# Two-layer hybrid trunk on one core: the second layer's filter spectra made in the first layer's expert stage, and its first two projection tiles multiplied token tile by token tile

## The chip, the cores and the metric

The kernel runs on one core of a Trainium2 chip. The metric is the device time of one execution in microseconds (us). Its engines: PE (TensorE, matrix products; PEld is its weight load), DVE (VectorE), ACT (ScalarE), POOL (GpSimd) and SP (SyncE, which here issues nearly all transfers). SBUF is the on-chip memory, PSUM the eight banks PE writes into, DRAM the memory beside the chip.

## The reference

384 tokens (128 context, 256 latent) pass through two layers. Only what the change touches is shown; attention, convolution and routing are cut.

```python
def hyena_filter_spectrum(L, p):             # depends on the weights alone, not on the tokens
    feats = concatenate([t, cos(ang), -sin(ang)])
    hid = sin(fr * (feats @ hy_w1 + hy_b1))
    hid = sin(fr * (hid @ hy_w2 + hy_b2))
    filt = (hid @ hy_w3).reshape(L, 2, 2, 256) * window
    return rfft(concatenate([filt[:, 0], 0, flipped filt[:, 1]]))

def trunk_layer(x, cond, p, ...):
    h = rms_norm(x) * (1 + sc1) + sh1        # "features"
    u = h @ p['w_in']                        # 1024 x 2816 projection
    y = concat(conformer(u_a), hyena(u_b, spectrum), attention(u_c)) @ p['w_out']
    x = x + g1 * rms_norm(y)
    h = rms_norm(x) * (1 + sc2) + sh2
    y = shared_expert(h) + sum of 8 routed experts of 64
    return x + g2 * rms_norm(y)
```

## The kernel before

Everything is written out by hand: each engine has its own program, in one fixed order, and they meet through semaphores (`pe_u`, `a_spec`, `d_filt` and so on; a name's first letters say which engine raises it). There is no scheduler. A wait holds back all that stands behind it on its engine or queue.

Each of the two layers (`l`) has these stages.

- **Entry.** Three token tiles of 128 are normalised on DVE, turned by PE (`to_features`, 8 transposes a tile), and scaled into `HT` by ACT and DVE (`features`). PE's `features_done(l, 0, 2)` waits for all three.
- **Projection stage.** Tiles of `u` are made in the order `ORDER`. The first two (`u_tile`, full fp32, weights stationary, 384 token columns moving) are followed by eight made from split weights (`u_high`, `u_rest`) and then by the wider token-major pieces. ACT rounds the split weights up (`high`), POOL and DVE take the rest (`low`).
- **The Hyena spectra.** `hidden` (two small products with a sine after each on ACT), `filters` (three token tiles, two products of 512 columns each, times a window on DVE) and `spectra` (three parts, cosine and sine products, copied by ACT into `KS`, a part of the tile `KSYS`). In layer 0 they run ahead of the projections, between the modulation's weight chunks. In layer 1 they stand between the projection tiles: `hidden` after tiles 0 and 1, `filters` after tiles 3 to 5, `spectra` after tiles 6 to 8. `z_turn` closes this part and `z_spectra` uses `KS`.
- **Attention**, `w_out`, routing.
- **Expert stage.** 34 steps `s`, in the order `WIDE`: 30 of two experts and four of one (steps 8, 15, 22 and 29). A step on PE is: eight rounds `k` of `gate_up` into bank 6, the slot list of step `s + 3` into bank 7 (`lists`), the scatter of step `s - 1` into banks 0 to 5, the turn of the activations (`flip`, bank 7), and `down` into banks 6 and 7. ACT copies banks 6 and 7 to `YH`, DVE subtracts to `YL`. SP streams 3 MB of weights an expert through four buffers (`raw`), and waits in `free` until `gate_up` or `down` has let a buffer go; POOL gathers the token rows from `h_rows`.

`KSYS` and `QKV` share their place with the expert stage's tiles, so nothing may be left in them across it. `GROW` holds the gate rows that `residual` (row set 0) and `weigh` (row set 1, at the end of the layer) multiply by. `SCR` is free in the expert stage once routing is done.

## Time and profile before

| | us |
|---|---|
| median of the 3 runs shown | 1668.37 |
| lowest and highest of them | 1667.53, 1670.67 |
| the profiled execution: its own time | 1666.3 |
| its span (first to last instruction) | 1664.5 |

| stage in the profiled execution | from to, us |
|---|---|
| layer 0: entry and its spectra | 0 to 49.8 |
| layer 0: projections up to `z_turn` | 49.8 to 93.7 |
| layer 0: expert steps 1 to 33, last scatter | 342.4 to 838.3 |
| layer 1: entry | 838.3 to 854.5 |
| layer 1: projections up to `z_turn` | 854.5 to 915.3 |

The first table says how far the profiled execution lies from the runs that a measurement compares: 2.1 us below their median. The second says where the stages lie; its times are starts of instructions on PE.

### The profile page before, as it was taken

To read this page: it belongs to the slowest core of one execution; us is meant where nothing else is said; L and a number is where in the kernel's file an instruction comes from. 1 tells how busy PE (TensorE), PEld (TensorE's weight loads), DVE (VectorE), ACT (ScalarE), POOL (GpSimd) and SP (SyncE) were. 2 spreads that over 40 slices of the span, in tenths; PEclk is the share of its full clock that TensorE was granted. 3 is DMA by queue.
4 is the path that set the end of the run, shared out by engine and by line. 5 is a ranking of instruction groups with operands and counts; after the bars stand their busy time and mean duration, and the time that the engine had idled before them with its cause. 6 is when DMAs were issued, how large, how long until landed. Compare 5 with 4: busy or idle time off the path is not lost.

```text
span 1664.5 us, 22820 instructions
## 1 busy us (share of the span) xinstructions
PE 1547.4 (93%) x7880; PEld 792.1 (48%) x7880; DVE 861.8 (52%) x2813; ACT 350.7 (21%) x794; POOL 468.3 (28%) x437
## 2 busy tenths in 40 slices
PE   6999899999998999999979997999999999999996
PEld 2886345434443444444457853463444444444443
DVE  3789664544444444444266986464444344444432
ACT  2521344011111111111153224330111111111111
POOL 0350010333333333333114301113333233333320
PEclk9999999999999999999989999999999999999999
DMA  9422934999999999999732247149999999999993
GB/s 399 157 107 92 378 131 176 414 405 413 413 413 413 414 413 412 413 415 413 292 133 102 101 157 317 77 178 408 398 413 414 413 413 412 415 412 412 414 414 163
DMA packets 82516, 534.83 MB, mean 321 GB/s; under 512 B 15120, under 2 KB 18460, under 8 KB 26336
## 3 DMA queue, kind: packets, MB, share of 16 engines
q1 hardware_dynamic: 69344, 508.13, 75.3%
q0 software_dynamic: 13056, 25.22, 4.1%
q8 instruction: 64, 1.05, 0.3%
q14 instruction: 52, 0.43, 0.1%
HBM read 537.95 MB, written 5.80 MB: 327 GB/s over the span
## 4 chain that ended last, share of the span: by engine, by line
PE 66%; DMA 24%; DVE 5%; SPq 2%; issue 2%; ACT 1%; POOL 0%; DVEq 0%; ACTq 0%
PE PSB L1007 24%; DMA RING<-in_exp_w_up 14%; PE PSB L1020 9%; DMA WB<-in_exp_w_up 8%; PE PSB L914 5%; PE PSB L1054 3%; PE PSB L1055 3%; PE PSB L999 2%; PE PSB L730 2%; DMA RING<-in_wmod 2%; PE PSB L950 1%; PE PSB L977 1%; PE PSB L960 1%; PE PSB L951 1%; PE PSB L976 1%
## 5 line engine op out<-in xcount | busy, mean ns | idle before, releaser
L1007 PE MATMUL PSB<-RING,EX 128*32 128x512 f32 (+2 forms) x1408 | 373.6, 605 | 27.0 <-DMA RING<-in_exp_w_up 15.9
L1007 PE MATMUL PSB<-WB,EX 128*32 128x512 f32 (+2 forms) x1344 | 368.5, 594 | 21.0 <-DMA WB<-in_exp_w_up 10.7
L604 POOL DMA_INDIRECT XG<-h_rows,IDX x272 | 279.4, 1027 | 141.4 <-issue 72.9
L613 POOL TENSOR_SCALAR SCAT<-CST,LSTT 128x384 fp32r<-128x384 f32 x68 | 84.9, 1249 | 562.1 <-DVE IDX L1928 520.4
L1020 PE MATMUL PSB<-RING,AT 128*32 128x512 f32 (+2 forms) x752 | 212.5, 599 | 0.0
L1007 PEld LDWEIGHTS PSB<-RING,EX 128*32 128x32 f32 (+2 forms) x1408 | 115.2, 126 | 182.4 <-issue 182.2
L1007 PEld LDWEIGHTS PSB<-WB,EX 128*32 128x32 f32 (+2 forms) x1344 | 113.7, 126 | 174.0 <-issue 174.0
L2005 DVE TENSOR_TENSOR YL<-PSB,YH 128x512 fp32r<-128x512 f32 x136 | 94.1, 692 | 191.0 <-ACT YH L1488 191.0
L1020 PE MATMUL PSB<-WB,AT 128*32 128x512 f32 (+2 forms) x672 | 189.1, 597 | 0.0
L1920 DVE COPY LCOL<-PSB 128x6 f32<-128x6 f32 x68 | 11.2, 165 | 335.8 <-PE PSB L1038 287.1
L1054 PE MATMUL PSB<-YH,SCAT 128*128 128x512 f32 x408 | 171.7, 421 | 2.8 <-DVE YL L2005 2.8
L1928 DVE TENSOR_SCALAR IDX<-LCOL 32x1 int32<-32x1 f32 x1088 | 157.3, 145 | 31.8
L1055 PE MATMUL PSB<-YL,SCAT 128*128 128x512 f32 x408 | 160.9, 394 | 0.0
L1488 ACT ACTIVATE YH<-PSB 128x512 fp32r<-128x512 f32 x136 | 81.2, 597 | 241.4 <-PE PSB L1020 241.4
L1481 ACT ACTIVATE SGM<-PSB 128x256 f32<-128x256 f32 x68 | 26.1, 383 | 498.3 <-PE PSB L1007 498.3
L596 POOL TENSOR_TENSOR ST<-ST,HALF 128x1 f32<-128x1 f32 x48 | 29.8, 621 | 261.9 <-DVE ST L2310 108.2
L1020 PEld LDWEIGHTS PSB<-RING,AT 128*32 128x32 f32 (+2 forms) x752 | 60.9, 129 | 81.6 <-issue 81.3
L1054 PEld LDWEIGHTS PSB<-YH,SCAT 128*128 128x128 f32 x408 | 77.6, 190 | 21.3 <-issue 4.9
L914 PE MATMUL PSB<-RING,YT 128*128 128x512 f32 x192 | 87.0, 603 | 0.0
L1020 PEld LDWEIGHTS PSB<-WB,AT 128*32 128x32 f32 (+2 forms) x672 | 51.9, 126 | 69.2 <-issue 68.9
L1977 DVE STREAM_TRANSPOSE EX<-XG 128x1024 f32<-128x1024 f32 x68 | 84.1, 1237 | 1.0 <-DMA XG<-h_rows,IDX 0.9
L2124 DVE SCALAR_TENSOR_TENSOR CA<-CB,PR,CA 128x399 f32<-128x399 f32 x120 | 83.4, 769 | 0.1
(314 smaller groups left out, 1966.0 us busy)
## 6 DMA issues: line engine op xcount, KB each, us to landing
RING<-in_exp_w_gate SPq DMA_DIRECT2D x64, 1024.0 KB, 14.7
RING<-in_exp_w_up SPq DMA_DIRECT2D x64, 1024.0 KB, 18.9
WB<-in_exp_w_gate SPq DMA_DIRECT2D x64, 1024.0 KB, 15.4
WB<-in_exp_w_up SPq DMA_DIRECT2D x64, 1024.0 KB, 19.1
RING<-in_exp_w_down SPq DMA_DIRECT2D x64, 1024.0 KB, 18.7
WB<-in_exp_w_down SPq DMA_DIRECT2D x64, 1024.0 KB, 19.1
RING<-in_wmod SPq DMA_DIRECT2D x16, 2048.0 KB, 11.7
KSYS<-in_wmod SPq DMA_DIRECT2D x8, 2048.0 KB, 10.5
```

Of the source, the lines that this page charges most:

```text
L604: pool.indirect_dma_start(XG[:, s % 2, g * 256:(g + 1) * 256], None, h_quarters, bass.IndirectOffsetOnAxis(ap=IDX[:, s, g:g + 1], axis=0), ...
L613: nc.gpsimd.tensor_scalar(SCAT[:, s % 2, :], cst("iota"), LSTT[:, s:s + 1], None, ALU.is_equal).then_inc(p_scat, 1)
L914: mm = nc.tensor.matmul(PS[YB[0][t] + hf][:, :], YT[:, f, t * P:(t + 1) * P], w[:, f, :], start=(f == 0), stop=(f == 7))
L1007: mm = nc.tensor.matmul(dst[s0:s0 + w, :].rearrange("p (w f) -> p w f", w=2), e(k, s0, w), rawgu[n % NBUF][:, k], start=(k == 0), stop=(k ...
L1020: mm = nc.tensor.matmul(dst[s0:s0 + w, :], a[:, j, s0:s0 + w], rawdn[n % NBUF][:, hf, j], start=(j == 0), stop=(j == 1))
L1054: nc.tensor.matmul(PS[piece][:, :], w, YHb[s % 2][:, cols], start=False, stop=False, skip_group_check=True)
L1055: mm = nc.tensor.matmul(PS[piece][:, :], w, YLb[s % 2][:, cols], start=False, stop=True, skip_group_check=True)
L1488: sc.activation(YHb[s % 2][:, hf * 512:(hf + 1) * 512], PS[6 + hf][:, :], ACT.Copy).then_inc(a_yh, 1)
L1928: v.tensor_scalar(IDX[32 * r:32 * r + 32, s, g:g + 1], LCOL[32 * g:32 * g + 32, 4:5], 4.0, 4.0 * NONE + r, ALU.mult, ALU.add).then_inc(d_l ...
L1977: v.transpose(EX2[:, s % 2].rearrange("p k (g j) -> p g k j", g=4), XG[:, s % 2, :].rearrange("p (g k j) -> p g k j", g=4, k=KD)).then_inc ...
L2005: v.tensor_tensor(YLb[s % 2][:, hf * 512:(hf + 1) * 512], PS[6 + hf][:, :], YHb[s % 2][:, hf * 512:(hf + 1) * 512].bitcast(F32), ALU.subtr ...
L2124: sig(v.scalar_tensor_tensor(out=CA[:, c, :], in0=src, scalar=cw[:, c, w:w + 1], in1=CA[:, c, :], op0=ALU.mult, op1=ALU.add), d_cv)
```

## The change

Layer 1's filter spectra leave its projection stage and are made in layer 0's expert stage, one small piece a step, in 14 of the 34 steps. PE multiplies each piece into bank 7 in the middle of `gate_up` (after round 3) and waits, ahead of `lists`, until DVE or ACT has read it. The pieces live in places that are free there: `GROW` (hidden values and the filters), `SCR` (the products with the window, then the finished spectra) and an unused strip (`EHID2`). The three finished parts are parked in DRAM (`ks_rows`, 512 KB each) by SP behind the weights of steps 16, 25 and 31, and read back into `KSYS` (1.5 MB) at the start of layer 1. Since `GROW` is taken, layer 0's second gate rows (1 MB) are read after the last expert's weights, and no longer ahead of the last `h_rows`.

Layer 1's first two projection tiles go to banks 6 and 7 and are multiplied a token tile at a time (`u_begin`), each as soon as that tile's features are there. Two semaphores of DVE's (`d_rt`, `d_res`) and one (`d_sort`) become one, `d_step`; the many lines that only rename them are left out below.

```diff
-            sb("unused1", [P, (NT - 2) * DM - 5 * P], c=me)
+            EHID2 = sb("EHID2", [P, (NT - 2) * DM - 5 * P], c=me)[0:64, :]
...
+        EWIN = (SCR[:, 0:512], SCR[:, 512:1024])
+        EARLY_HID = {6: 0, 8: 1}
+        EARLY_FILT = {10: (0, 0), 11: (0, 1), 17: (1, 0), 18: (1, 1), 19: (2, 0), 20: (2, 1)}
+        EARLY_SPEC = {12: (0, 0), 13: (0, 1), 21: (1, 0), 22: (1, 1), 27: (2, 0), 28: (2, 1)}
+        SPEC_OUT = {16: 0, 25: 1, 31: 2}
...
+        def UB(l, i):
+            return 6 + i if l > 0 and i < 2 else 3 + i % 3
...
                 if l > 0:
+                    sp.wait_ge(ks_out, 16 * NT)
+                    sp.dma_start(KSYS[:, 0:NT * 1024].rearrange("p (q n) -> p q n", q=NT), ks_rows.rearrange("q p n -> p q n")).then_inc(ks_in, 16)
                     sp.wait_ge(d_x, 6 * l)
...
-                    if t == 2:
+                    if t == 2 and l + 1 == DEPTH:
                         sp.wait_ge(d_x, 6 * l + 3)
                         gate_rows_in(l, 1)
...
+                    if s in SPEC_OUT and l + 1 < DEPTH:
+                        q = SPEC_OUT[s]
+                        sp.wait_ge(a_spec, 6 * (l + 1) + 2 * q + 2)
+                        sp.dma_start(ks_rows[q], SCR[:, 0:1024]).then_inc(ks_out, 16)
+                if l + 1 < DEPTH:
+                    gate_rows_in(l, 1)
...
+            def u_begin(l, t):
+                features_done(l, 0, t)
+                for i in range(2):
...
+                    for k in range(KD):
+                        mm = nc.tensor.matmul(PS[UB(l, i)][:, t * P:(t + 1) * P], w[:, k, :], HT[:, k, t * P:(t + 1) * P],
+                                              start=(k == 0), stop=(k == KD - 1))
+                    if t == 2:
+                        mm.then_inc(pe_u, 1)
...
+                    if l + 1 < DEPTH and k == 3 and (s in EARLY_HID or s in EARLY_FILT or s in EARLY_SPEC):
+                        pe.wait_ge(d_yl, 2 * (NU * l + s))
+                        early(l + 1, s)
                 mm.then_inc(pe_gu, 1)
+                if l + 1 < DEPTH:
+                    early_read(l + 1, s)
...
+                elif s in EARLY_SPEC:
+                    q, part = EARLY_SPEC[s]
+                    pe.wait_ge(d_filt, K_FILT * l + (4 if q == 0 else K_FILT))
+                    f = EFA if part == 0 else EFB
+                    if q == 0:
+                        mm = nc.tensor.matmul(PS[7][:, :], cst("cf1" if part == 0 else "sf1"), f[0], start=True, stop=True)
+                    else:
+                        w = cst("cf2" if part == 0 else "sf2").rearrange("p (t f) -> p t f", t=2)
+                        for t in range(2):
+                            mm = nc.tensor.matmul(PS[7][:, :], w[:, t, (q - 1) * P:q * P], f[1 + t], start=(t == 0), stop=(t == 1))
+                    mm.then_inc(pe_spec, 1)
...
+                    for t in range(NT):
+                        u_begin(l, t)
...
                 for i in range(10):
+                    if l > 0 and i < 2:
+                        continue
...
-                    if l > 0 and i < 2:
-                        hidden(l, i)
-                    if l > 0 and 3 <= i < 6:
-                        filters(l, i - 3)
-                    if l > 0 and 6 <= i < 9:
-                        spectra(l, i - 6)
...
+                    if l + 1 < DEPTH and s in EARLY_SPEC:
+                        q, part = EARLY_SPEC[s]
+                        act.wait_ge(pe_spec, NT * (l + 1) + 2 * q + part + 1)
+                        if part == 0:
+                            act.wait_ge(ks_out, 16 * q)
+                        own.sig(sc.activation(EWIN[part], PS[7][:, :], ACT.Copy), a_spec)
                     act.wait_ge(pe_gu, NU * l + s + 1)
...
+                    if l + 1 < DEPTH:
+                        early(l + 1, s)
                     if s + 3 < NU:
                         list_out(l, s + 3)
```

The last two lines are DVE's: there `early` reads bank 7 (the argument of the sine, or the filter times the window) between the turn of the gathered rows and `list_out`. ACT takes the sine at the end of steps 6 and 8, behind the copies to `YH`.

**PE, step 22 of layer 0's expert stage** (one expert; `L1007`/`L1044` is `gate_up`, `L1038`/`L1075` `lists`, `L1054`, `L1055`/`L1091`, `L1092` the scatter). Before:

```order
L1020 MATMUL PSB<-WB,AT 64x512
L1007 MATMUL PSB<-WB,EX 128x512 x8
L1038 MATMUL PSB<-WS,ONEHOT 128x6 x3
L1054 MATMUL PSB<-YH,SCAT 128x512
L1055 MATMUL PSB<-YL,SCAT 128x512
```

And of the change:

```order
L1057 MATMUL PSB<-WB,AT 64x512
L1044 MATMUL PSB<-WB,EX 128x512 x4
L1172 MATMUL PSB<-GROW,CST 128x512 x2
L1044 MATMUL PSB<-WB,EX 128x512 x4
L1075 MATMUL PSB<-WS,ONEHOT 128x6 x3
L1091 MATMUL PSB<-YH,SCAT 128x512
```

The two products of a spectrum (`L1172`) now cut `gate_up` in two, and `lists` behind it writes the same bank 7.

**PE, the start of layer 1's projection stage** (`L870`/`L893` is `to_features`, `L994` `u_tile`, `L741` and `L744` `hidden`, `L950`, `L951`/`L973`, `L974` `u_high`). Before:

```order
L870 MATMUL PSB<-CST,YT 128x128 x24
L994 MATMUL PSB<-HT,RING 128x384 x8
L741 MATMUL PSB<-PR 64x384
L994 MATMUL PSB<-HT,RING 128x384 x8
L744 MATMUL PSB<-CO,PR 64x384
L950 MATMUL PSB<-HTH,GROWH 128x384
L951 MATMUL PSB<-HTH,RINGL 128x384
```

And of the change:

```order
L1270 REGISTER_ALU
L1270 COMPARE_AND_BRANCH
L1269 UNCONDITIONAL_BRANCH
L893 MATMUL PSB<-CST,YT 128x128 x24
L1016 MATMUL PSB<-HT,RING 128x128 x48
L973 MATMUL PSB<-HTH,GROWH 128x384
L974 MATMUL PSB<-HTH,RINGL 128x384
```

Sixteen products of 384 columns have become 48 of 128 (`u_begin`), and `hidden` is gone from between them.

**SP's queue, the end of layer 0's expert stage.** Before:

```order
L548 DMA RING<-in_exp_w_gate 128x2048
L549 DMA RING<-in_exp_w_up 128x2048
L560 DMA WB<-in_exp_w_down 128x2048 [waits pe_dn]
L560 DMA RING<-in_exp_w_down 128x2048 [waits pe_dn]
L335 TENSOR_LOAD NRD [waits d_nrd,pe_dn]
```

And of the change:

```order
L565 DMA RING<-in_exp_w_gate 128x2048
L566 DMA RING<-in_exp_w_up 128x2048
L577 DMA WB<-in_exp_w_down 128x2048 [waits pe_dn]
L577 DMA RING<-in_exp_w_down 128x2048 [waits pe_dn]
L466 DMA GROW<-g_rows 128x2048
L345 TENSOR_LOAD NRD [waits d_nrd,pe_dn]
```

The gate rows are read behind the last weights, with no wait of their own.

## Rows read from the trace of the kernel before

**Rows 1.** Windows: span, busy us by engine, granted clock, DMA share, GB/s

```profile
350.00:352.00 2.00, 2.00 (x11) 1.64 (x11) 1.78 (x10) 0.00 (x0) 0.00 (x0) 1.00 0.85 270
352.00:820.00 468.00, 444.30 (x2382) 199.66 (x2381) 201.78 (x800) 62.37 (x127) 163.19 (x152) 0.99 1.01 413
820.00:838.00 18.00, 16.48 (x73) 8.29 (x74) 3.24 (x8) 1.96 (x4) 0.00 (x0) 1.00 0.05 18
852.00:853.00 1.00, 1.00 (x7) 0.84 (x5) 0.77 (x3) 0.88 (x4) 0.00 (x0) 0.69 0.68 262
```

**Rows 2.** Waits, 340 to 840 us: who for whom, us, times, longest

```profile
PE PSB L1007 <- DMA RING<-in_exp_w_up: 12.8, 8, 2.8
PE PSB L1007 <- DMA WB<-in_exp_w_up: 11.0, 7, 2.2
```

**Rows 3.** Timeline of PE, expert steps 27, 32, 33: start, us; idle before in brackets

```profile
732.70 8.78 PE L1007 MATMUL PSB<-RING,EX 128*64 128x512 f32 x32 [2.50 <-DMA RING<-in_exp_w_up]
...
805.26 0.61 PE L1007 MATMUL PSB<-RING,EX 128*64 128x512 f32 x1 [0.90 <-DMA WB<-in_exp_w_up]
...
820.10 0.61 PE L1007 MATMUL PSB<-WB,EX 128*64 128x512 f32 x1 [0.96 <-DMA RING<-in_exp_w_up]
```

**Rows 4.** Timeline of PE, projection stages of layer 0 and layer 1

```profile
49.83 10.59 PE L994 MATMUL PSB<-HT,RING 128*128 128x384 f32 x32 [1.27 <-ACT HT L1391]
...
93.71 0.82 PE L787 MATMUL PSB<-CST,CO 128*128 128x128 f32 x6
...
854.54 5.40 PE L994 MATMUL PSB<-HT,RING 128*128 128x384 f32 x16 [1.51 <-ACT HT L1391]
859.87 0.85 PE L741 MATMUL PSB<-PR 17*64 17x384 f32 x2
...
875.33 1.99 PE L753 MATMUL PSB<-PR,CO 64*128 64x512 f32 x4
...
894.14 1.88 PE L769 MATMUL PSB<-QKV,CST 128*128 128x512 f32 x4
...
900.09 3.59 PE L773 MATMUL PSB<-QKV,CST 128*128 128x512 f32 x8
...
915.29 0.81 PE L787 MATMUL PSB<-CST,CO 128*128 128x128 f32 x6
```

**Rows 5.** Timelines of PE and ACT, layer 1's entry

```profile
849.40 3.63 PE L870 MATMUL PSB<-CST,YT 128*128 128x128 f32 x16 [0.49 <-DVE YT L1722]
...
849.49 4.50 ACT L1391 ACTIVATE HT<-PSB,MODC,ASC 128x128 f32<-128x128 f32 x12
```

**Rows 6.** Timeline of PE: fp32 products of 128 columns, then of 256

```profile
119.55 0.60 PE L813 MATMUL PSB<-CST,KSYS 128*128 128x128 f32 x4
119.99 1.89 PE L818 MATMUL PSB<-CST,KSYS 128*128 128x256 f32 x8
```

**Rows 7.** Timeline of PE: the convolution's mean, layer 0 and layer 1

```profile
170.99 1.56 PE L826 MATMUL PSB<-CB,CST 128*128 128x384 f32 x4 [0.26 <-ACT QKV L1575]
...
992.57 1.56 PE L826 MATMUL PSB<-CB,CST 128*128 128x384 f32 x4 [0.27 <-ACT QKV L1575]
```

**Rows 8.** Timeline of SP's queue: last expert load, next layer's first loads

```profile
804.83 0.38 SPq L560 DMA_DIRECT2D RING<-in_exp_w_down  x1
838.57 1.29 SPq L446 DMA_DIRECT2D RING<-in_wfm  x3
```

**Rows 9.** Transfers by line: count, KB each, median us from issue to landing

```profile
out_os<-X SPq DMA_DIRECT2D x2, 512.0 KB, 2.6
```

**Rows 10.** Timelines of DVE and ACT, expert step 13

```profile
528.52 0.17 DVE L1920 COPY LCOL<-PSB 128x6 f32<-128x6 f32 x1 [6.39 <-PE PSB L1038]
...
528.09 0.38 ACT L1481 ACTIVATE SGM<-PSB 128x256 f32<-128x256 f32 x1 [8.37 <-PE PSB L1007]
```

**Rows 11.** Timelines of ACT and DVE, layer 1: rounded features, split weights

```profile
856.67 2.93 ACT L1619 ACTIVATE HTH<-HT 128x1024 fp32r<-128x1024 f32 x3
...
856.87 1.23 DVE L2156 TENSOR_TENSOR RINGL<-RING,GROWH 128x1024 fp32r<-128x1024 f32 x1 [0.73 <-ACT GROWH L1559]
```

More of the change, by code:

```diff
@@ L2199, in _ @@
                 if l == 0:
+                    sines()
                     scalars()
@@ L2228, in _ @@
                 low(l, 0)
-                if l > 0:
-                    hidden(l, 0)
                 low_tokens(l)
                 low(l, 1)
-                if l > 0:
-                    hidden(l, 1)
-                    for t in range(NT):
-                        filters(l, t)
                 dve.wait_ge(const_in, 32)
```

199 lines of the change are left out of this document (130 added, 69 removed).

## The prediction

> **What bounds the kernel now.** I read the chain of work that ended last to find the stages, then windows and waits for the expert stage of layer 0, then PE's timeline across both layers' projection stages, because the change takes work out of one and puts it into the other.
>
> In the expert stage the transfers set the pace. From 352 to 820 us the sixteen DMA engines are busy all the time, at 413 GB/s, and PE is not: 444.3 of 468 us [rows 1]. The reader is to see what PE's idle time is: 15 waits, 23.8 us in all, each ahead of `gate_up` and each for a weight load [rows 2]. The last two steps still wait, 0.90 and 0.96 us [rows 3], so the stage ends when the last load has come, plus one step. A step costs PE 13.9 us of its own (820.10 - 0.96 - 805.26) [rows 3]. But a step of one expert costs PE as much and the DMA half, so PE falls behind at steps 8, 15, 22 and 29 and catches up between them: the slack is real, and uneven.
>
> In the projection stage PE sets the pace. Layer 0 goes from its first projection product (49.83) to `z_turn` (93.71) in 43.88 us, layer 1 from 854.54 to 915.29 in 60.75 [rows 4]. It is the same work but for the spectra. From `z_turn` to the convolution's mean both layers take the same time, 77.28 us (170.99 - 93.71, 992.57 - 915.29) [rows 4, 7]. So layer 0 shows what layer 1 does without the spectra.
>
> **1. The spectra leave layer 1: -16.9 us.** The difference of the two stages is 60.75 - 43.88 = 16.87. Its parts agree: `hidden` twice 0.85, `filters` three times 1.99, `spectra` 1.88 and twice 3.59, 16.7 together [rows 4]. DVE's and ACT's shares leave with it. No other limit comes into sight, since in layer 0 the same split of weights on ACT, POOL and DVE keeps PE fed at that pace. The bounds: all 16.9, or, if something in layer 1 that layer 0 lacks holds PE, half of it. What layer 1 has and layer 0 lacks is the read-back of 1.5 MB, 3.8 us of DMA at 413 GB/s [rows 1]. It stands in SP's queue behind the three loads issued at 838.57 [rows 8], and `z_spectra` wants it only after `z_turn`, today at 915.29 [rows 4]; I take nothing for it.
>
> **2. The token-tile products: -1.5 us.** Today PE stands idle 1.51 us between the last transposes (849.40 + 3.63 = 853.0) and its first product at 854.54 [rows 4, 5]: it waits for ACT, which scales the three tiles one after another from 849.49 to 853.99 [rows 5]. Token tiles 0 and 1 are ready before PE has turned tile 2, so `u_begin` can run from 853.0 and tile 2's part finds its features done. Do smaller products cost more? Four products of 128 columns start 0.44 us apart from what follows (119.99 - 119.55), 0.11 us each [rows 6]; an instruction of 384 columns takes 10.59 / 32 = 0.33 [rows 4]. 96 times 0.11 is 10.6, against 10.6: nothing. The clock is back by then: 0.69 is the mean of the window 852 to 853 [rows 1], so it rises from 1.2 to 2.4 GHz within it, and the present first product runs 16 instructions in 5.40 us [rows 4], the pace of layer 0. If it were at 1.2 GHz through the first token tile, 32 instructions would cost 0.11 more each, 3.5 us; bounds -1.5 and +2. What is late next? `u_high` needs the rounded features (856.67 + 2.93 = 859.6) and the first low weights (856.87 + 1.23 = 858.1) [rows 11], both ahead of the end of `u_begin` at about 863.5.
>
> **3. The expert stage gets longer: +4.3 us.** Two things come in. The DMA gets three stores of 524,288 bytes, 1.27 us each at 413 GB/s [rows 1], all queued ahead of the weights of steps 17, 26 and 32: +3.8 us on a queue that has no gap. PE gets the same 16.7 us of products, in 14 steps.
>
> Does PE's slack hold them? Through step 26 it does, with each wait shrinking: the additions of 0.85 to 1.8 us a step meet waits that add up to 23.8 us [rows 2]. The tail decides, since its waits are small. Step 27 starts when its load comes, 2.54 us later than now because two stores are ahead of it: 735.24. Its present start follows a wait of 2.50 us, and its `gate_up` is slow, 8.78 us: from there to step 32 the five steps take 71.7 us (804.36 - 732.70), where five times 13.9 is 69.5 [rows 3]. I take it that nothing of that changes. Steps 27 and 28 each get a two-token-tile spectrum, 3.59 / 2 = 1.8 us [rows 4]. From there PE waits for nothing until step 32, which it now reaches at 805.26 - 0.90; it will reach it at 804.36 + 2.54 + 3.6 = 810.5. The load is there at 805.26 + 3.81 = 809.1. So PE, not the DMA, is late by then. One step on, PE is ready at 810.5 + 13.9 = 824.4 and the load lands at 820.10 + 3.81 = 823.9 [rows 3]. The stage ends 4.3 us later (824.4 - 820.1), of which 3.8 are the stores and the rest PE's.
>
> Inside a step the new hand-overs cost nothing if DVE and ACT are free when bank 7 fills. They are: in the `gate_up` of step 13 DVE stands idle 6.39 us and ACT 8.37 [rows 10]. The product comes after half of `gate_up`, and what follows on DVE is at most four operations, of 384 or 512 columns, where one of 1024 takes 1.23 us [rows 11]: about 2.5 us, in the second half of an idle time of 6.39. Without that cover each of the 14 steps would be longer by what is left over. Queued behind PE's new wait are `lists`, the scatter and `flip`; behind DVE's wait for the product, `list_out` and the activations.
>
> The stores' price has no row of its own. Below, it is nothing; above, the issue-to-landing time of 512 KB to DRAM with an empty queue, 2.6 us [rows 9], three times 7.8. I take 3.8, since in this stage transfers follow each other without gaps and only a mover's time counts. PE's share lies between nothing and all 16.7.
>
> The Trainium skill has a rule against this step. "DMA: Bandwidth & Descriptors", section "Anatomy of one DMA — SWDGE (gpsimd) path", gives a transfer a fixed part of about 2.0 us, mostly the wait for the write's receipt, and bytes over 436 GB/s: 3.2 us for each store by my estimate, 9.6 for three where the sum has 3.8. It speaks of completion, and the queue here shows transfers back to back at 413 GB/s.
>
> **4. The gate rows move: 0.** Behind the last weights they take 1 MB / 413 GB/s = 2.5 us. The last load is issued at 804.83 [rows 8], and from 820 to 838 the DMA engines are nearly empty, share 0.05 [rows 1]; the rows are wanted after 838.57. Leaving their old place frees 2.5 us ahead of the first weights, but the stream runs dry at 350 to 352 us (270 GB/s, share 0.85) [rows 1], where it waits for PE to free a buffer, so a head start is lost there. Bounds: -2.5 to +2.5.
>
> **The sum.** -16.9 - 1.5 + 4.3 = -14.1 us. From the profiled execution's 1666.3 that makes 1652.2. The runs' median lies 2.1 us above that execution, and a measurement is a median: 1654.3, so **1654 us**. What a measurement of this kernel can tell from no change is about 0.2%, 3.3 us.
>
> **Rivals.**
>
> *A. The stores or PE cost more than their share.* Each store holds the queue until its bytes are confirmed, for the 2.6 us of [rows 9]: 7.8 for three, 4.0 more than I have: 1658. The same price if PE is later by 0.3 us a step than I think, because the products break the stream of `gate_up`. For it: the tail has under 1 us to give. Against it: 1 MB loads follow each other at 413 GB/s [rows 1]. The Trainium skill's page named above would make this rival 1660, with its 9.6 us.
>
> *B. The stage absorbs more.* The wait ahead of step 27 shrinks enough that PE's slow `gate_up` does not come, 2.2 us (71.7 - 69.5) [rows 3], and the DMA's head start of 2.5 us is not lost at the dry place, so that neither holds the other: 1654 - 2.2 - 2.5 = 1649.
>
> *C. Half the gain in layer 1 is lost* to a new limit (split weights on POOL, or loads that the read-back pushes): 1654 + 8.4 = 1662. Layer 0's stage speaks against it.
>
> *D. Slower than before.* PE's new wait ahead of `lists` ends late, because DVE reads bank 7 only after the turn of the next step's gathered rows, which waits for POOL's gather and for DMA that the stores delay. The wait then stands on PE in all 14 steps and nothing is absorbed. The stage already has 3.8 from the stores and would have all 16.7 of the products, 20.5 against the 18.4 gained; at a stall of 0.5 us a step, 7 more: 1668.4 - 18.4 + 27.5 = 1677.5. It decides from 0.1 us of stall a step, once all of the products are exposed. DVE's idle 6.39 us in `gate_up` [rows 10] speaks against it.
>
> *E. It does nothing:* the same exposure without a stall, +2.1: 1670.
>
> **Chances.** The forecast 0.65 (1651 to 1657), A 0.12, B 0.09, C 0.06, D 0.04, E 0.04. Faster by over 0.2%: 0.92; within: 0.04; slower: 0.04. For the range I leave out D and E and most of C, and reach just below B and above A: 1648 to 1661.
>
> **What would show it.** PE's first projection product of layer 1 right behind the last transposes, with no wait for ACT; then 44 us to `z_turn` less the early start; layer 0's last `gate_up` about 4 us later than 820.1, with PE's waits for weights down from 23.8 to some 10 us; no wait of PE's for DVE or ACT ahead of `lists`. The forecast is wrong if PE waits at `lists` in the 14 steps, if the DMA's rate falls where the stores lie, or if PE waits inside layer 1's projections for low weights.

## The result, and the profile after

The changed kernel takes 1649.59 us, the median of 4 executions (1646.94 to 1654.17). The kernel before takes 1669.52 beside it (4 executions, 1667.53 to 1671.24). The ratio is 0.9888, 95% interval 0.9869 to 0.9906: 1.1% faster, 19.9 us between the medians. The forecast was 1654, in a range of 1648 to 1661. The time lies in the range, near its lower end, below the 1651 to 1657 that the forecast gave the best chance, and the gain is larger than the 14.1 us of the sum. The two profiled executions stand 16.3 us apart (1666.3 and 1649.99; spans 1664.5 and 1648.2).

The expert stage of layer 0 first. Windows of the changed kernel: stretch, its length, busy time of PE, PE's weight loads, DVE, ACT and POOL, granted clock, DMA share, GB/s.

```profile
350.00:352.00 2.00, 2.00 (x12) 1.60 (x10) 1.69 (x12) 0.38 (x1) 0.00 (x0) 1.00 0.85 291
352.00:820.00 468.00, 456.87 (x2405) 198.70 (x2405) 212.59 (x816) 70.96 (x138) 162.86 (x152) 1.00 1.01 413
820.00:838.00 18.00, 16.23 (x74) 6.68 (x70) 3.13 (x6) 3.15 (x6) 0.17 (x1) 1.00 0.31 130
850.00:858.00 8.00, 7.35 (x32) 6.59 (x33) 6.78 (x17) 6.81 (x18) 2.14 (x8) 0.50 1.00 421
858.00:860.00 2.00, 2.00 (x17) 2.00 (x16) 0.87 (x4) 1.84 (x4) 0.00 (x0) 0.81 1.02 410
```

Against [rows 1], the DMA engines' rate is the same 413 GB/s, and PE is busy 12.6 us longer in the same 468 us. The stores did not lower the stream's rate; PE filled its idle time. The waits of PE, 340 to 840 us (who for whom, us in total, times, longest), say the same against [rows 2]: 23.8 us have become 12.1.

```profile
PE PSB L1044 <- DMA RING<-in_exp_w_up: 6.3, 7, 1.6
PE PSB L1044 <- DMA WB<-in_exp_w_up: 5.8, 6, 1.6
```

PE's timeline in step 27, which has an early product, and at the start of steps 32 and 33 (start, us, idle time before in brackets):

```profile
734.65 3.65 PE L1044 MATMUL PSB<-RING,EX 128*64 128x512 f32 x16 [1.59 <-DMA RING<-in_exp_w_up]
738.24 1.98 PE L1172 MATMUL PSB<-GROW,CST 128*128 128x512 f32 x4
...
740.15 3.65 PE L1044 MATMUL PSB<-RING,EX 128*64 128x512 f32 x16
743.74 0.50 PE L1075 MATMUL PSB<-WS,ONEHOT 128*128 128x6 f32 x3
...
744.41 0.40 PE L1092 MATMUL PSB<-YL,SCAT 128*128 128x512 f32 x1
744.65 0.40 PE L1091 MATMUL PSB<-YH,SCAT 128*128 128x512 f32 x1
...
808.49 0.59 PE L1044 MATMUL PSB<-RING,EX 128*64 128x512 f32 x1
...
823.30 0.61 PE L1044 MATMUL PSB<-WB,EX 128*64 128x512 f32 x1 [0.96 <-DMA RING<-in_exp_w_up]
```

The product (L1172) lies between the two halves of `gate_up` (L1044), and `lists` (L1075) follows with no idle time before it. In the whole stage PE waits for DVE once, 1.4 us at a scatter product and the same in both kernels, and never for ACT. Step 27's `gate_up` runs at its normal pace, 3.65 us a half, where [rows 3] had 8.78 for the whole behind a wait of 2.50. Step 32 no longer waits, step 33 does.

What made that `gate_up` slow in the kernel before is the granted clock, at 1.2 GHz (0.50) for most of this window of it:

```profile
732.70:736.00 3.30, 3.30 (x10) 1.38 (x12) 0.55 (x1) 0.00 (x0) 0.52 (x1) 0.57 1.00 391
```

In the changed kernel it is 1.00 from 734.65 to 742 us, behind a wait of 1.59. The stage ends 3.2 us later by the clock of the trace (823.30 against 820.10), 3.9 us later counted from its first `gate_up`.

PE's timeline at layer 1's entry, and at `z_turn` and the convolution's mean, against [rows 4, 5, 7]:

```profile
850.16 1.97 PE L893 MATMUL PSB<-CST,YT 128*128 128x128 f32 x8 [8.39 <-DVE YT L1807]
852.62 3.91 PE L893 MATMUL PSB<-CST,YT 128*128 128x128 f32 x16 [0.49 <-DVE YT L1807]
856.32 12.04 PE L1016 MATMUL PSB<-HT,RING 128*128 128x128 f32 x96
868.12 0.42 PE L973 MATMUL PSB<-HTH,GROWH 128*128 128x384 f32 x1
...
901.66 0.81 PE L810 MATMUL PSB<-CST,CO 128*128 128x128 f32 x6
...
978.94 1.24 PE L849 MATMUL PSB<-CB,CST 128*128 128x384 f32 x3 [0.26 <-ACT QKV L1664]
```

ACT scales the tiles' features beside it:

```profile
852.71 4.50 ACT L1469 ACTIVATE HT<-PSB,MODC,ASC 128x128 f32<-128x128 f32 x12
```

The 96 token-tile products (L1016) stand right behind the last transposes, without the wait of 1.51 us that stood there, while ACT still scales until 857.2. But they take 12.04 us, not 10.6: by the windows above the granted clock is at 1.2 GHz (0.50) from 850 to 858, and PE had stood idle for 8.39 us before the first transposes. From the end of these products to `z_turn` it is 33.3 us, as in layer 0 [rows 4]. The stage from the first transposes to `z_turn` is down from 68.36 to 51.50 us, and from there to the convolution's mean it is 77.28 us in both kernels.

One stretch that no step of the forecast speaks of is shorter too: from `z_turn` of layer 1 to the first `gate_up` of its expert stage it takes 180.08 us instead of 182.74. The code there is the same.

### The profile page after: what moved, and what is told of

The parts are those of the page before. It is cut to its first block, busy times and chain, and to the rows that moved or that the text cites. A ratio compares the mean times of both kernels' runs of the same rounds, so it can differ in the third digit from the quotient of the medians.

```text
span 1648.2 us, 22973 instructions
## 1 busy us (share of the span) xinstructions
PE 1546.5 (94%) x7944; PEld 789.8 (48%) x7944; DVE 868.6 (53%) x2813; ACT 356.0 (22%) x799; POOL 465.5 (28%) x437
## 4 chain that ended last, share of the span: by engine, by line
PE 67%; DMA 23%; DVE 6%; issue 2%; SPq 2%; ACT 1%; POOL 0%; DVEq 0%; ACTq 0%
PE PSB L1044 24%; DMA RING<-in_exp_w_up 16%; PE PSB L1057 9%; DMA WB<-in_exp_w_up 5%; PE PSB L937 5%; PE PSB L1091 3%; PE PSB L1092 3%; PE PSB L1036 3%; PE PSB L753 1%; DMA RING<-in_wmod 1%; PE PSB L974 1%; PE PSB L1000 1%; PE PSB L983 1%; PE PSB L973 1%; PE PSB L999 1%
## 5 line engine op out<-in xcount | busy, mean ns | idle before, releaser
L1044 PE MATMUL PSB<-RING,EX 128*32 128x512 f32 (+2 forms) x1408 | 373.9, 602 | 19.6 <-DMA RING<-in_exp_w_up 11.4
L1044 PE MATMUL PSB<-WB,EX 128*32 128x512 f32 (+2 forms) x1344 | 370.4, 594 | 16.5 <-DMA WB<-in_exp_w_up 8.7
L1044 PEld LDWEIGHTS PSB<-RING,EX 128*32 128x32 f32 (+2 forms) x1408 | 112.5, 126 | 176.5 <-issue 176.3
L1044 PEld LDWEIGHTS PSB<-WB,EX 128*32 128x32 f32 (+2 forms) x1344 | 111.8, 126 | 171.6 <-issue 171.6
L1091 PE MATMUL PSB<-YH,SCAT 128*128 128x512 f32 x408 | 171.7, 421 | 2.8 <-DVE YL L2118 2.8
L1092 PE MATMUL PSB<-YL,SCAT 128*128 128x512 f32 x408 | 161.1, 395 | 0.0
L1091 PEld LDWEIGHTS PSB<-YH,SCAT 128*128 128x128 f32 x408 | 77.6, 190 | 21.2 <-issue 4.9
## 6 DMA issues: line engine op xcount, KB each, us to landing
WB<-in_exp_w_gate SPq DMA_DIRECT2D x64, 1024.0 KB, 14.1
```

The source lines that it names most:

```text
L1044: mm = nc.tensor.matmul(dst[s0:s0 + w, :].rearrange("p (w f) -> p w f", w=2), e(k, s0, w), rawgu[n % NBUF][:, k], start=(k == 0), stop=(k ...
L1091: nc.tensor.matmul(PS[piece][:, :], w, YHb[s % 2][:, cols], start=False, stop=False, skip_group_check=True)
L1092: mm = nc.tensor.matmul(PS[piece][:, :], w, YLb[s % 2][:, cols], start=False, stop=True, skip_group_check=True)
```

## The experiments

The table puts the runs together, as parts of their profiled executions. "Stage 0" is from the first to the last `gate_up` of layer 0's expert stage, "entry" from the first transposes of layer 1 to its `z_turn`, "attention 1" from there to layer 1's first `gate_up`, with the mean granted clock of that stretch.

| kernel | stage 0 | entry | attention 1 (clock) | median, us |
|---|---|---|---|---|
| before | 528.27 | 68.36 | 182.74 (0.97) | 1669.52 |
| before, again | 529.24 | 68.62 | 183.38 (0.95) | 1667.83 (one) |
| before, token tiles alone | 528.07 | 67.98 | 181.39 (0.97) | 1666.13 |
| changed | 532.16 | 51.50 | 180.08 (0.98) | 1649.59 |
| changed, again | 532.77 | 50.47 | 180.76 (0.97) | 1650.51 |
| whole tiles | 532.56 | 51.07 | 181.63 (0.98) | 1655.07 |
| no stores | 528.33 | 50.08 | 183.85 (0.96) | 1648.52 |
| 30 products at the entry | 532.87 | 48.35 | 182.55 (0.97) | 1666.81 |
| 8 products at the entry | 533.03 | 49.58 | 180.09 (0.98) | 1652.89 |
| 8 products, whole tiles | 531.22 | 51.64 | 183.06 (0.96) | 1652.75 |
| 8 products, and in attention | 531.12 | 50.15 | 184.17 (0.96) | 1653.46 |
| products doubled | 534.92 | 50.20 | 184.18 (0.95) | 1657.50 |
| two stores late | 530.78 | 51.32 | 179.80 (0.98) | 1648.04 |
| three stores late | 529.28 | 50.49 | 180.88 (0.97) | 1649.77 |

The medians are of 5 or 6 executions (4 for the first rows of the two kernels, 12 for token tiles alone and for the 30 products), the kernel before beside them between 1667.4 and 1668.0. Stage 0 scatters: seven profiles share the changed kernel's code there (changed twice, whole tiles, and the four with 30 or 8 products), and they take 531.12 to 533.03 us; three share the code before, 528.07 to 529.24. Layer 1's expert stage takes 536.2 to 537.0 us from first to last `gate_up` in all fourteen, so it gives nothing and takes nothing.

**Whole tiles: the change without its token-tile products.**

```diff
-            return 6 + i if l > 0 and i < 2 else 3 + i % 3
+            return 3 + i % 3
...
-                    for t in range(NT):
-                        u_begin(l, t)
...
-                    if l > 0 and i < 2:
-                        continue
```

> The changed kernel without its token-tile products: the spectra are made early as in the change, but the first two projection tiles of layer 1 are multiplied as whole tiles after all three token tiles. By the forecast's step 2 this is 1.5 us slower than the changed kernel (1651.1 against its median of 1649.6), and PE waits about 1.5 us between the last transposes and its first product. The rival, from the trace of the changed kernel, where the granted clock stays at 0.50 until 858 us and the 96 small products take 12.04 us: what the early start saves the low clock takes back, so the two kernels agree within 0.5 us and z_turn of layer 1 stands within 0.5 us of where it stands now relative to the first transposes (51.5 us after them).

Its entry takes 51.07 us against 51.50: by the number the rival, not the forecast's 1.5 us. PE waits for ACT again (start, us, idle before):

```profile
857.51 1.97 PE L893 MATMUL PSB<-CST,YT 128*128 128x128 f32 x8 [8.40 <-DVE YT L1803]
859.97 3.09 PE L893 MATMUL PSB<-CST,YT 128*128 128x128 f32 x16 [0.49 <-DVE YT L1803]
864.73 7.66 PE L1031 MATMUL PSB<-HT,RING 128*128 128x384 f32 x23 [1.66 <-ACT HT L1465]
```

But the two executions differ in the clock too. The 16 transposes take 3.09 us here and 3.91 in the changed kernel, so the clock came back earlier in this run, and the comparison is not of the token tiles alone. From the first product to `z_turn` it takes 43.85 us (51.07 + 857.51 - 864.73), where layer 0 takes 43.88 [rows 4].

The median is 1655.07, 5.5 us above the changed kernel's. The profiled execution, the slowest of the six (1658.55), is already 4.1 us late at layer 0's first transposes (43.42 against 39.35), ahead of anything that the edit touches, and its attention of layer 0 takes 2.7 us longer. Why the other five (1651.91 to 1656.60) lie high as well, no trace shows.

**Token tiles alone: the kernel before with `u_begin`.**

```diff
...
+                    u_begin(l, 0)
+                    hidden(l, 0)
+                    u_begin(l, 1)
+                    u_begin(l, 2)
...
```

> The kernel before with the token-tile products alone; the spectra stay in layer 1's projection stage, the first of their products between the token tiles. By the forecast's step 2 it is 1.5 us faster than the kernel before; by the rival (the low clock takes the early start back) it is within 0.5 us of it. In both cases the stage from the first transposes of layer 1 to z_turn shows it, 68.4 us in the kernel before: 66.9 by the forecast, 67.9 to 68.9 by the rival.

The entry takes 67.98 us where the two profiles of the kernel before have 68.36 and 68.62, and the ratio of the times is 0.9993 (0.9979 to 1.0007). That is 0.4 to 0.6 us, the rival's number, but not the rival's reason (PE's timeline):

```profile
853.47 3.74 PE L997 MATMUL PSB<-HT,RING 128*128 128x128 f32 x32
...
866.17 0.83 PE L748 MATMUL PSB<-CO,PR 64*64 64x384 f32 x2 [0.84 <-ACT CO L1553]
```

The products start 6.03 us behind the first transposes (847.44), where the kernel before takes 7.61 (854.54 - 846.93), and the granted clock is 1.00 from 853.4 on. The low clock takes nothing back from them. What the early start gains is lost behind them, 0.84 us of it in a new wait for ACT's sine, ahead of `hidden`'s second product.

**No stores.**

```diff
...
-                        sp.dma_start(ks_rows[q], SCR[:, 0:1024]).then_inc(ks_out, 16)
...
```

The waits for these stores go with them, and layer 1's convolution does without its spectra, as the expectation says.

> The changed kernel without its three stores of 512 KB; the read-back takes as many bytes of an expert's weights instead, so that layer 1's convolution is computed with these for its spectra. By the sum (1.27 us each at 413 GB/s) the last gate_up of layer 0's expert stage starts 3.8 us earlier, 819.5 instead of 823.3, and the kernel gains 3.8 us. If each store costs 3.2 us of queue, the fixed 2.0 us of the Trainium skill's page and its bytes, it is 9.6 us. If instead PE is the limit once the stores are gone, only PE's waits in the tail are to be had: 0.96 us ahead of the last step, so about 1 us.

Stage 0 takes 528.33 us, 3.8 and 4.4 us less than in the two profiles of the changed kernel, and 2.8 to 4.7 less than in the seven with its stage. That is 0.9 to 1.6 us a store, about the sum's price of 1.27, and not 9.6 for three. It is also the time of the kernel before, so with no stores all of the products, 17.5 us of PE's time in this trace, cost the stage nothing. How close that is, PE's timeline at steps 27 and 33 shows:

```profile
733.25 3.65 PE L1043 MATMUL PSB<-RING,EX 128*64 128x512 f32 x16 [1.22 <-DMA RING<-in_exp_w_up]
...
820.79 0.59 PE L1043 MATMUL PSB<-WB,EX 128*64 128x512 f32 x1
```

Behind step 27's first product PE waits for no load any more; these 87.54 us are PE's own. The seven profiles with the stores take 88.60 to 88.65 there, with a wait ahead of step 33. The entry takes 50.08 us here, because the clock is back early: in this run it is at 1.00 when the token-tile products begin, and they take 10.88 us.

```profile
847.50:853.40 5.90, 5.32 (x24) 4.56 (x25) 5.25 (x12) 4.76 (x13) 2.14 (x8) 0.52 1.00 426
853.40:856.00 2.60, 2.60 (x26) 2.60 (x25) 2.03 (x8) 2.57 (x6) 0.00 (x0) 1.00 1.01 408
```

**30 products at the entry, to keep PE busy.**

```diff
+                    for j in range(30):
+                        nc.tensor.matmul(PS[7][:, :], ident, cst("win0")[:, 0:512], start=True, stop=True)
```

> The changed kernel with 30 products of the identity and a constant, 512 columns each, into a free bank while PE waits for the first transposes of layer 1 (8.39 us of idle time; 30 products at 0.23 us are 6.9 us). If the low clock is what makes the first transposes (24 in about 5.9 us) and the token-tile products (12.04 us) slow, and it is low because PE stood idle, then the granted clock is 1.0 from 850 to 859 us, the token-tile products take 10.6 us, the transposes half, and the kernel gains 1.5 to 3.4 us, the less the more the scaling of the features on ACT holds PE. If the clock falls for another reason, nothing changes.

The products were dearer than expected, and hold the transposes up by 17.5 us (PE's timeline):

```profile
841.84 26.00 PE L1318 MATMUL PSB<-CST 128*128 128x512 f32 x60
867.67 1.95 PE L893 MATMUL PSB<-CST,YT 128*128 128x128 f32 x16
870.84 1.16 PE L893 MATMUL PSB<-CST,YT 128*128 128x128 f32 x8 [1.23 <-DVE YT L1809]
871.84 10.88 PE L1016 MATMUL PSB<-HT,RING 128*128 128x128 f32 x96
```

So the kernel is slow, but the question is answered for this run: the granted clock is 1.00 (2.4 GHz) from 842 to 885 us, 16 transposes take 1.95 us instead of 3.91, the 96 products 10.88 instead of 12.04, and the entry 48.35 instead of 51.50 us. With PE kept busy, the low clock did not come.

**8 products at the entry.**

```diff
+                    for j in range(8):
+                        nc.tensor.matmul(PS[7][:, :], ident, cst("win0")[:, 0:512], start=True, stop=True)
```

> The changed kernel with 8 products of the identity and a constant, 512 columns each, in PE's idle time ahead of the first transposes of layer 1. In the run with 30 of them each took 0.87 us (26.00 / 30), not 0.23, which held the transposes up by 17.5 us; 8 take 6.9 us of the 8.39. From the first transposes to z_turn that run needed 48.35 us at a granted clock of 1.0, against 51.50 in the changed kernel. If the low clock there comes from PE's idle time, the stage again takes 48.4 to 49.5 us with the first transposes where they are now, 850 us, and the kernel gains 2 to 3 us; if the features then wait for DVE and ACT instead, it gains nothing.

Now the products fit into the idle time, and the windows show the clock at 1.00 throughout:

```profile
842.00:850.00 8.00, 7.60 (x21) 3.33 (x19) 6.27 (x5) 5.71 (x13) 3.05 (x4) 1.00 0.80 304
850.00:856.00 6.00, 2.89 (x21) 2.52 (x22) 5.28 (x11) 4.94 (x14) 2.23 (x9) 1.00 1.03 438
856.00:868.00 12.00, 12.00 (x107) 12.00 (x106) 8.62 (x17) 9.30 (x18) 0.00 (x0) 1.00 0.43 173
```

The entry takes 49.58 us, 1 to 2 us less than in the changed kernel and less of a gain than expected: with the transposes quick, PE waits for DVE's normalized rows before each of the three tiles, 1.42, 1.30 and 0.78 us. The whole kernel is not faster: 1652.89, ratio 0.9902 (0.9886 to 0.9918), with the changed kernel at 1650.51 beside it. Its profiled execution was the fastest of its six (1648.53).

**8 products, whole tiles.** The two edits together.

```diff
-            return 6 + i if l > 0 and i < 2 else 3 + i % 3
+            return 3 + i % 3
...
+                    for j in range(8):
...
-                        u_begin(l, t)
...
```

> The same 8 products, and the first two projection tiles as whole tiles. At the full clock the forecast's step 2 should hold: without the token-tile products PE waits for ACT ahead of its first projection product, and the stage from the first transposes to z_turn is 1.5 us longer than in the kernel with the 8 products and the token-tile products. The rival: the early start is worth nothing at the full clock either, and the two stages agree within 0.5 us, as they do at the low clock (51.07 and 51.50).

The entry takes 51.64 us, 2.1 more than with token tiles, and 1.5 of it is the wait for ACT:

```profile
849.78 1.16 PE L893 MATMUL PSB<-CST,YT 128*128 128x128 f32 x8 [1.42 <-DVE YT L1805]
852.24 3.82 PE L893 MATMUL PSB<-CST,YT 128*128 128x128 f32 x16 [1.31 <-DVE YT L1805]
857.57 4.75 PE L1031 MATMUL PSB<-HT,RING 128*128 128x384 f32 x14 [1.50 <-ACT HT L1467]
```

The comparison is not clean: in this execution the clock fell in spite of the products, some 3 us behind the first transposes (0.72 from 850 to 856, the 16 transposes 3.82 us). It was back at 1.00 from 856 on, so the whole tiles themselves ran at full speed, again 43.85 us from the first of them to `z_turn`. The wait for ACT that step 2 names is here; that the early start is worth just this at the full clock is argued, not shown.

**8 products at the entry, and some in attention.**

```diff
+                        for j in range({7: 3, 8: 1}.get(i, 0)):
+                            nc.tensor.matmul(PS[2][:, 0:TOK], ident, cst("win0")[:, 0:TOK], start=True, stop=True)
                         pe.wait_ge(d_P, K_P * l + 4 * u + 3)
```

> The kernel with the 8 products, and in the attention of both layers 3 more of 384 columns ahead of the transposes of the seventh unit, where PE waits 2.56 us for DVE, and one ahead of the eighth's (0.98 us). In every profile so far the granted clock falls to 0.50 within 2 us behind that wait and stays there for 4 to 8 us in which PE is busy all the time. If the wait is the cause, the clock stays at 1.0 there in both layers, and from the convolution's mean to the first gate_up of each expert stage it takes 2 to 4 us less: 4 to 8 us for the kernel. If PE is not the limit there (transfers, DVE's softmax), the clock stays up and the time does not change.

The expectation failed: the kernel takes no less time. In layer 0 the clock holds over the filled waits, and falls just behind them (windows):

```profile
205.00:216.00 11.00, 8.62 (x56) 4.72 (x55) 10.01 (x25) 4.98 (x15) 1.10 (x2) 1.00 1.01 428
216.00:220.00 4.00, 4.00 (x15) 2.31 (x16) 2.46 (x8) 1.45 (x8) 0.55 (x1) 0.61 0.43 180
```

A wait of 1.77 us for DVE stands ahead of the next unit. In layer 1 the attention takes 184.17 us, as long as in any run. At the entry the clock fell here too, in spite of the 8 products (0.60 from 852 to 856, 16 transposes 3.67 us), and was back for the token-tile products.

Whether the filling moved the fall is not shown. The clock did not fall behind that wait in every profile, as the expectation has it: in token tiles alone and in no stores it held behind the seventh unit's wait (1.74 and 1.73 us there) and fell at 215 us. The kernel with the 8 products at the entry alone, which leaves the wait as it was (2.43 us, until 206.48), holds the clock there as well:

```profile
206.00:215.00 9.00, 5.92 (x46) 3.51 (x46) 8.30 (x19) 4.33 (x13) 1.10 (x2) 1.00 1.00 427
```

From 215 to 220 us it is at 0.66 in that kernel.

**The changed kernel again.**

> The changed kernel once more, without an edit, beside the three others. If the 2.66 us that it gained in the attention of layer 1 belong to the change, its profile shows them again: 180.1 us from z_turn of layer 1 to the first gate_up, against 182.7 in the kernel before. If they hang on where the clock falls, which the kernel without the stores (183.9), that with whole tiles (181.6) and that with token tiles alone (181.4) suggest, this execution lands anywhere from 180 to 184.

Entry 50.47, attention 180.76. The other kernels of the family, all but one with not a line changed in that stretch, have 179.80 to 184.18. At the entry the clock is back earlier than in the first profile, between 856 and 858 us, and the token-tile products take 11.01 us instead of 12.04:

```profile
856.65 11.01 PE L1016 MATMUL PSB<-HT,RING 128*128 128x128 f32 x96
```

**The kernel before again.**

> The kernel before once more, without an edit, for a second profile of it. Its medians lie 2 us above its first profile's execution, those of the changed kernel lie on theirs. If that is where the clock falls in the two attention stages, this execution shows another time there than 198.1 us (layer 0, z_turn to the first gate_up) or 182.7 (layer 1), with the same 528.3 in layer 0's expert stage, 68.0 to 68.4 from the first transposes of layer 1 to z_turn, and 536.6 in layer 1's expert stage. If something of the change itself gains more than the sum has, one of these three differs.

Stage 0 529.24, entry 68.62, layer 1's expert stage 536.94: the parts that the change touches are as they were. The attention of layer 0 takes 196.66 us here against 198.12, that of layer 1 183.38. One window over the whole of attention 1, in this run, in the changed kernel, with the products doubled and with two stores late:

```profile
915.84:1099.22 183.38, 174.56 (x779) 105.07 (x778) 131.82 (x307) 60.87 (x167) 25.29 (x24) 0.95 0.39 151
```

```profile
901.66:1081.74 180.08, 170.32 (x779) 102.41 (x778) 131.83 (x307) 60.91 (x167) 25.29 (x24) 0.98 0.40 154
```

```profile
903.18:1087.36 184.18, 174.69 (x780) 104.82 (x778) 131.79 (x307) 60.87 (x167) 25.30 (x24) 0.95 0.39 150
```

```profile
899.83:1079.63 179.80, 170.12 (x780) 102.21 (x778) 131.81 (x307) 60.80 (x168) 25.28 (x24) 0.98 0.40 154
```

The same 779 or 780 instructions keep PE busy 170.1 to 174.7 us, and the granted clock goes with it: 0.98 with the two short ones, 0.95 with the two long ones. DVE's and ACT's busy times do not move. In the table all stretches at 0.95 or 0.96 take 183.06 to 184.18 us, all at 0.97 take 180.76 to 182.74, all at 0.98 take 179.80 to 181.63.

**The early products doubled on PE.** Each product of PE's `early` is issued twice, the first layer's, the second's, the filters' and the spectra's alike; two of the five lines:

```diff
+                        mm = nc.tensor.matmul(PS[7][:, :], cst("cf1" if part == 0 else "sf1"), f[0], start=True, stop=True)
...
-                        for t in range(2):
+                        for t in (0, 1, 0, 1):
```

> The changed kernel with each of the early products on PE made twice in its step (16.7 us more of PE's time in the 14 steps, nothing else). In the changed kernel's stage PE still waits some 12 us for weights, and the products that are in it now cost the stage nothing to speak of (528.3 without the stores, as in the kernel before). If the forecast's picture of the slack is right, the last of them in steps 27 and 28 are too late to be absorbed: the stage of 532.2 us becomes 2.6 to 4.7 us longer. If PE has more slack than its waits show, it is under 1 us; if the waits are no slack at all, it is 16.7.

Stage 0 takes 534.92 us, 2.2 to 2.8 more than in the changed kernel, and nearly all waits for weights are gone:

```profile
PE PSB L1044 <- DMA WB<-in_exp_w_up: 0.8, 1, 0.8
PE PSB L1044 <- DMA RING<-in_exp_w_up: 0.3, 1, 0.3
```

The products and their doubles take 32.5 us of PE's time, 15.0 more than the 17.5 of the changed kernel (from the start of each piece to the product behind it). Some 12 of the 15.0 us were absorbed, about the 11.0 us of waits that went. So the waits are slack, as the forecast took them to be, and this is about its end. The whole kernel is 7 to 8 us slower than the changed one; its attention 1 at a clock of 0.95 has a part in that.

**Two stores late.** The second and third stores go behind the last weights, and the third spectrum stays in the place of its filters.

```diff
-        SPEC_OUT = {16: 0, 25: 1, 31: 2}
+        SPEC_OUT = {16: 0}
+        ESP = (EWIN, EWIN, (GROWF[:, 0:512], GROWF[:, 512:1024]))
...
+                    sp.dma_start(ks_rows[1], SCR[:, 0:1024]).then_inc(ks_out, 16)
+                    sp.dma_start(ks_rows[2], GROWF[:, 0:1024]).then_inc(ks_out, 16)
+                    sp.wait_ge(ks_out, 16 * NT)
                     gate_rows_in(l, 1)
```

> The changed kernel with two of the three stores moved: the second and third frequency tiles' spectra stay where they are made (the third in the place of the first two halves of its filters) and are stored behind the last weights, where the DMA engines are nearly empty, and the gate rows wait for them. By the price that the runs with and without the stores show (four stores' worth aside, 1.27 to 1.33 us each), layer 0's expert stage from the first to the last gate_up takes 2.5 us less than in the changed kernel, 529.7 instead of 532.2, and the kernel gains 2.5 us. The rival: the two stores delay the gate rows or the rows before layer 1, so the interval from the last gate_up to the first transposes, 26.8 us, grows by as much.

Stage 0 takes 530.78 us: 1.4 to 2.0 less than in the two profiles of the changed kernel, not 2.5, and only 0.3 to 2.3 less than in the seven with its stage. The rival did not come, 26.80 us from the last `gate_up` to the first transposes as in all. What is clear of the scatter is the tail (timeline, steps 27 and 33):

```profile
734.17 1.08 PE L1049 MATMUL PSB<-RING,EX 128*64 128x512 f32 x4 [1.27 <-DMA RING<-in_exp_w_up]
...
821.71 0.59 PE L1049 MATMUL PSB<-WB,EX 128*64 128x512 f32 x1
```

It is the same 87.54 us without a wait as with no stores, 1.1 less than with the stores in their places, and PE's own. The median is 1648.04 (1646.34 to 1649.65), the lowest in the table; ratio 0.9882 (0.9863 to 0.9901), which overlaps the changed kernel's 0.9869 to 0.9906.

**Three stores late, products turned.** The first frequency tile is made last, sums and differences in place, so that no spectrum has to leave before the weights are through.

```diff
+        EARLY_FILT = {10: (1, 0), 11: (1, 1), 12: (2, 0), 13: (2, 1), 23: (0, 0), 24: (0, 1)}
+        EARLY_SPEC = {17: (1, 0), 18: (1, 1), 20: (2, 0), 21: (2, 1), 26: (0, 0), 27: (0, 1)}
...
+                    for q, src in enumerate((GROWF[:, 1024:2048], SCR[:, 0:1024], GROWF[:, 0:1024])):
+                        sp.dma_start(ks_rows[q], src).then_inc(ks_out, 16)
```

> The changed kernel with all three stores behind the last weights: the order of the tiles is turned (the first frequency tile last), the filters' sums and differences are made in place, and each spectrum stays where its filters were. The last two products on PE are one token tile each, in steps 26 and 27. With two stores moved, PE waits for no load from step 27 on (87.54 us to the last gate_up, as without any store), so there PE's products of steps 27 and 28 set the end. If both limits are named rightly, the stage falls back to what it was before the change, 528.3 us from the first to the last gate_up (changed kernel 532.2 and 532.8, two stores moved 530.8), with waits for weights ahead of the last two steps again, and the kernel gains 4 us on the changed kernel: 1646. If PE's own time is the limit anyway, the stage stays at 530 to 531; if the stores and the gate rows behind the weights delay layer 1, the 26.8 us from the last gate_up to the first transposes grow.

Stage 0 takes 529.28 us, what the kernel before again has (529.24), and the waits ahead of the last two steps are back (timeline):

```profile
805.23 0.61 PE L1044 MATMUL PSB<-RING,EX 128*64 128x512 f32 x1 [0.86 <-DMA WB<-in_exp_w_up]
...
820.10 0.61 PE L1044 MATMUL PSB<-WB,EX 128*64 128x512 f32 x1 [0.98 <-DMA RING<-in_exp_w_up]
```

Both limits of the tail were named rightly, and some 3 of the stage's 3.7 us are won back, which is clear of the scatter; the profiled span is 1645.2, the shortest of all. The median, 1649.77 (1647.00 to 1655.80), does not show it. The attention stages scatter by more than the gain, so that this version cannot be called faster than the changed kernel.

## Why the prediction was right, and where not

The four steps came to -13.8 us where the sum has -14.1: two of them missed, by 0.9 one way and 0.6 the other, and the misses nearly cancel. The rest of the gain lies in stretches that no step speaks of. The measured 1649.59 is rival B's number, 1649, but B's account is not what happened (steps 3 and 4). That the misses nearly cancel, and that the rest is just small enough for the range, is luck.

Two profiles each of the kernel before and of the changed one give the parts: entry -17.5 us (51.0 against 68.5), stage 0 +3.7 (532.5 against 528.8), attention 1 -2.6 (180.4 against 183.1), all else -0.5; the spans' difference is -16.95.

**Step 1, the spectra (forecast -16.9): right.** The two kernels with whole tiles take 43.85 us each from their first projection product to `z_turn`, where the kernel before takes 60.75 and layer 0 takes 43.88. Layer 0 did show what layer 1 does without the spectra, and rival C is out.

**Step 2, the token tiles (forecast -1.5): mis-sized, -0.6 on average of the two profiles.** The wait for ACT went, as written. The step that failed is the sentence "The clock is back by then", which took one window of one execution for a fixed place. The kernel before has entries of 68.5 us on average, which less the 16.9 of step 1 are 51.6. In the changed kernel the clock came back behind 858 in one profile, the products took 12.04 us, and the entry, 51.50, gained next to nothing; it came back between 856 and 858 in the other, the products took 11.01, and the entry, 50.47, gained 1.1. Where the clock was back before the products (no stores, products doubled), the entry took 50.08 and 50.20, 1.5 and 1.4 less than 51.6 and so the forecast's size. With PE kept busy and the clock at 1.00 throughout, the entry took 48.35 and 49.58.

The transposes show what the low clock costs: 16 of them take 3.91 us behind the idle 8.39 us and 1.95 behind a busy PE. The Trainium skill's "TensorE: Matmul & The Clock Gate", section "HAM oscillation — how this bites in real kernels", says that a wait between products lets the clock fall, so that the next ones start cold. The traces agree there. But two of the three runs with 8 products in that idle time lost the clock all the same, behind the next waits, of 1.42 and 1.31 us and of 1.43 and 1.30; the third kept it with waits of the same length.

**Step 3, the expert stage (forecast +4.3): +3.7, right in the stores, off in the tail.** The stores cost 3.8 to 4.4 us by the two profiles of the changed kernel (2.8 to 4.7 by all seven with its stage), about their bytes at the stream's rate. Rival A's 7.8 us are out. The Trainium skill's "DMA: Bandwidth & Descriptors", section "Anatomy of one DMA — SWDGE (gpsimd) path", gives one transfer a fixed part of about 2.0 us beside its bytes, 9.6 us for three stores by the forecast's estimate; for these, which SP queues behind other transfers, the runs do not bear that out. The step that failed is "I take it that nothing of that changes": step 27's slow `gate_up` did go. It was slow at a granted clock of 0.57 behind a wait of 2.50 us; with the wait down to 1.59 the clock stayed at 1.00. That is the first half of rival B. With it PE was on time for step 33, and the last load, not PE, set the end. The runs with fewer stores show PE's tail one step behind: 87.54 us from step 27 that no load shortens. Rival D is out, as PE waits for DVE no longer than in the kernel before.

**Step 4, the gate rows (forecast 0): right.** From the last `gate_up` to the first transposes it is 26.8 us in all runs whose entry was not held up, with the rows before the stage, behind it, or behind the stores. The head start of 2.5 us that rival B hoped for is lost, as the forecast had it: step 7 starts 138.0 us after the first `gate_up` in the kernel before and in the changed one. B's stage would be 0.4 us shorter than before, and it is 3.7 longer.

**What no step had: -2.6 us in attention 1.** There the granted clock goes with the time: 180 to 182 us at 0.98, 183 to 184 at 0.95. Kernels that differ from the changed one only elsewhere land anywhere in 179.80 to 184.18, so the two short stretches of the changed kernel are no proof that the change makes them short. Its medians lie 17.5 to 19.9 us below those of the kernel before, where the sum has 14.1. What the rest of 3 to 6 us is, and whether the clock falls less in the changed kernel as a rule, stays open: the runs show that this stretch can make such a difference, not why it would do so for one of the two kernels.

## What to carry to other kernels

Work on an engine that waits for weights can be nearly free until its waits are gone, and the waits of the last few steps decide when that is: put nothing late there that could stand earlier, and put stores behind the last loads (here the stage got shorter by it, and the kernel's time did not show it). A gap that let the matmul engine idle cost again behind it, so price products behind a long wait at the low clock, and take the place where the clock returns from several executions. When a gain is larger than its sum, look for the rest in stretches that the edit did not touch, and repeat the unchanged kernels before crediting it. When a run bears out a rival by its number, look in its trace for the rival's reason too.

## What the runs showed of the hardware

An fp32 product of 512 columns with two plain fp32 operands takes two instructions and 0.87 us (26.00 / 30), where the scatter's products of the same shape follow each other 0.24 us apart (744.41, 744.65). I had expected the second figure for the first.

The granted clock fell in gaps that seem alike and at other places in other executions of the same program: in layer 0's attention the two profiles of the changed kernel differ by 1.4 us (198.01 and 196.58 to the first `gate_up`), those of the kernel before by 1.5. Filling PE's idle time ahead of layer 1's transposes kept the clock at 1.00 up to the transposes in all four runs that did it, and behind them in two of the four. The whole kernel took no less time: 1652.89 with 8 products and 1653.46 with some in attention besides, against 1649.59 and 1650.51.

In the expert stage the kernel before lost the clock behind a wait of 2.50 us (0.57 over the next 3.3 us); in the changed kernel, whose longest wait there is 1.6 us, it is 1.00 from 352 to 820 us. Of two such waits in the second profile of the kernel before, the clock fell behind one of 2.55 us and held behind one of 2.64.
